# Hybrid encoder step: input tiles normalised in place by ScalarE and transposed as they are, rope ahead of the hidden tiles on VectorE

## What was changed

GpSimd's diagonal matrices and its normalised copies are gone. ScalarE multiplies each x tile, in both layers, by its roots in place at the start of the step at whose end TensorE transposes it, as plain transposes. In the second layer ScalarE waits for the tile's store first, and the slot is given to the load of tile t+3 only after the tile's transpose. In the indexer's chunks VectorE does rope first and takes the hidden tile's halves in the first two quarters of the next step; ScalarE splits it after taking the transposed rows. Those rows of the indexer's chunks now go to the bank out_bank, in a ring of their own. GpSimd lowers a weight slice ahead of the first layer's hidden tile.

```diff
+ROOT_UNITS = {}
+for i_ in range(-1, STEPS + 2):
+    for what, due in (("first", roots_first(i_)), ("ret", roots_ret(i_))):
+        if due is not None:
+            ROOT_UNITS[what, i_] = len(ROOT_UNITS)
+NORM_UNIT = {(l_, t_): ROOT_UNITS["first", step_of(l_ - 1, OUT1, t_) + XLAG] for l_ in range(1, DEPTH) for t_ in range(NT)}
+UNIT_NORM = {unit_: lt_ for lt_, unit_ in NORM_UNIT.items()}
+
...
             if q == TURN_QUARTER:
-                if kind(i) in ("idx", "ret", "att"):
+                if kind(i) in ("ret", "att"):
                     turns.append(("q", i))
...
+IDX_TURN_AT = {("q", g): n for n, g in enumerate(k for k in range(STEPS) if kind(k) == "idx")}
...
+        idx_turns = Ring([out_bank], IDX_TURN_AT, [idx_turned], [idx_turn_taken])
         logits = Ring(logit_banks, LOGIT_AT, logit_full, logit_taken)
         att_logits = Ring([*logit_banks, spare], ATT_LOGIT_AT, att_full, att_taken)
+
+        def turns_of(g):
+
+            return idx_turns if kind(g) == "idx" else turns
...
-                    m = x_before(n)[-1]
-                    if m < NT:
-                        turns.wait_full(sp, ("h", 0, m, 1))
-                    else:
-                        sp.wait_ge(xn_ready, min(m, DEPTH * NT - 1) - NT + 1)
+                    m = min(x_before(n)[-1], DEPTH * NT - 1)
+                    turns.wait_full(sp, ("h", m // NT, m % NT, 1))
...
+            def turn(key, pieces, ring=turns):
+
+                ring.wait_free(pe, key)
                 for n, piece in enumerate(pieces):
-                    ins = nc.tensor.transpose(turns.bank(key)[:, n * P:(n + 1) * P], piece, ident[:])
-                turns.filled(ins, key)
+                    ins = nc.tensor.transpose(ring.bank(key)[:, n * P:(n + 1) * P], piece, ident[:])
+                ring.filled(ins, key)
...
-            def turn_input(t):
-
-                pe.wait_ge(diagonal_ready, t + 1)
-                n = tokens(t)
+            def turn_hidden(l, t):
+                pe.wait_ge(xn_ready, l * NT + t + 1)
                 for u in (0, 1):
-                    key = ("h", 0, t, u)
-                    turns.wait_free(pe, key)
-                    for b in range(4):
-                        k = 4 * u + b
-                        ins = nc.tensor.matmul(turns.bank(key)[:, b * P:(b + 1) * P], xt(t)[0:n, k * P:(k + 1) * P],
-                                               root_diagonal[0:n, t % 2, :], start=True, stop=True)
-                    turns.filled(ins, key)
-
-            def turn_hidden(l, t):
-                if l == 0:
-                    turn_input(t)
-                    return
-                pe.wait_ge(xn_ready, (l - 1) * NT + t + 1)
-                for u in (0, 1):
-                    src = xn(l, t)
+                    src = xt(l * NT + t)
                     turn(("h", l, t, u), [src[:, (4 * u + b) * P:(4 * u + b + 1) * P] for b in range(4)])
...
+                              [src[:, 256:384]]), turns_of(i))
...
+            def normalise(l, t):
+
+                n = l * NT + t
+                if l:
+                    act.wait_ge(rstd_ready, NORM_UNIT[l, t] + 1)
+                    act.wait_ge(x_stored[x_slot(n)], 16 * sum(1 for m in range(NT, n + 1) if x_slot(m) == x_slot(n)))
+                    scale = rstd[:, NORM_UNIT[l, t] % 2, 1:2]
+                else:
+                    act.wait_ge(input_rooted, t + 1)
+                    scale = input_root[:, t % 2, :]
+                nc.scalar.activation(xt(n), xt(n), ACT.Copy, scale=scale).then_inc(xn_ready, 1)
+
             def take_turn(g):
-                turns.wait_full(act, ("q", g))
-                src = turns.bank(("q", g))
+                ring = turns_of(g)
+                ring.wait_full(act, ("q", g))
+                src = ring.bank(("q", g))
...
+            normalise(0, 0)
...
+            normalise(0, 1)
...
             for i in range(-1, STEPS + 2):
-                for l, t in hidden_turns(i - 1):
-                    if l == 0:
-                        split_hidden(l, t)
+                if i < 0:
+                    split_hidden(0, 1)
+                for l, t in hidden_turns(i):
+                    normalise(l, t)
                 if i + 1 < STEPS:
                     if weight_slice(i + 1) is not None:
                         split_weights(weight_slice(i + 1))
@@ -1449,6 +1461,9 @@
                         take_turn(i)
                     if q == TURN_QUARTER and has_cache_turn(i):
                         take_cache(i)
+                    if q == TURN_QUARTER and i >= 0 and kind(i) == "idx":
+                        for l, t in hidden_turns(i - 1):
+                            split_hidden(l, t)
...
                 for l, t in hidden_turns(i - 1):
-                    if l:
+                    if kind(i) == "out":
                         split_hidden(l, t)
...
-            def input_diagonal(t):
+            def input_roots(t):
 
                 s = t % 2
                 pool.wait_ge(x_squared, 2 * t + 2)
@@ -1535,38 +1553,23 @@
                 nc.gpsimd.tensor_scalar(input_mean[:, s, :], q[:, 0:1], q[:, 1:2], EPS, ALU.add,
                                         ALU.add).then_inc(input_summed, 1)
                 pool.wait_ge(input_summed, t + 1)
+                if t >= 2:
+                    pool.wait_ge(xn_ready, t - 1)
                 nc.gpsimd.tensor_tensor(input_root[:, s, :], input_mean[:, s, :], minus_half[:],
                                         ALU.pow).then_inc(input_rooted, 1)
-                if t >= 2:
-                    turns.wait_full(pool, ("h", 0, t - 2, 1))
-                pool.wait_ge(input_rooted, t + 1)
-                nc.gpsimd.tensor_scalar(root_diagonal[:, s, :], ident[:], input_root[:, s, :], None,
-                                        ALU.mult).then_inc(diagonal_ready, 1)
...
-            def norm_x(l, t):
-
-                n = l * NT + t
-                pool.wait_ge(rstd_ready, roots[0])
-                wait_x(pool, n)
-                if t >= xns(l):
-                    pool.wait_ge(h_lo_ready, hidden_half(l, t - xns(l), 1) + 1)
-                else:
-                    pool.wait_ge(value_stored, 16 * NKV * NT * l)
-                nc.gpsimd.tensor_scalar(xn(l, t), xt(n), rstd[:, (roots[0] - 1) % 2, 1:2], None,
-                                        ALU.mult).then_inc(xn_ready, 1)
-
...
                 for l, t in hidden_turns(i - 2):
                     if l:
                         lower_hidden(l, t)
-                if roots_first(i) and roots_first(i)[3] == 2:
-                    l, t, lo, hi = roots_first(i)
-                    norm_x(l + 1, t - XLAG)
                 if input_rows(i) is not None:
-                    input_diagonal(input_rows(i))
-                for l, t in hidden_turns(i - 1):
-                    if l == 0:
-                        lower_hidden(l, t)
+                    input_roots(input_rows(i))
+                if i < 0:
+                    lower_hidden(0, 1)
                 if i + 1 < STEPS and weight_slice(i + 1) is not None:
                     lower_weights(weight_slice(i + 1))
+                for l, t in hidden_turns(i - 1):
+                    if l == 0 and i >= 0:
+                        lower_hidden(l, t)
                 if roots_ret(i) is not None:
                     ret_units.append(roots[0])
                     take_roots(0, 3)
...
                                            src.rearrange("p (h s n) -> p h s n", s=2, n=half)[:, :, ::-1, :], sn,
                                            ALU.mult))
                 if ro >= 2:
-                    turns.wait_full(dve, ("q", ROPE_STEPS[ro - 2]))
+                    turns_of(ROPE_STEPS[ro - 2]).wait_full(dve, ("q", ROPE_STEPS[ro - 2]))
                     if keys_stored_before(g):
                         dve.wait_ge(key_stored[ro % 2], keys_stored_before(g))
                 fence()
...
                     dve.wait_ge(mods_ready, 1)
                 else:
                     dve.wait_ge(half_ready, halves[-1] + 1)
-                    if t >= 2:
-                        dve.wait_ge(h_lo_ready, hidden_half(0, t - 2, 1) + 1)
+                if t >= xns(l):
+                    dve.wait_ge(h_lo_ready, hidden_half(l, t - xns(l), 1) + 1)
+                elif l:
+                    dve.wait_ge(value_stored, 16 * NKV * NT * l)
                 for u in halves:
                     key = ("h", l, t, u)
                     turns.wait_full(dve, key)
...
                         dve.wait_ge(proj_taken, i + 1)
                     unit = mean_squares(t, lo, hi)
                 for l, t in hidden_turns(i - 1):
-                    if l:
+                    if l and kind(i) != "idx":
                         take_hidden(l, t)
                 if kind(i) != "idx":
                     take_group(i)
...
                     if q == 0:
                         for n in passes_here[:half]:
                             count_pass(n)
```

(35 more changed lines are left out.)

## The computation

```python
def rms_norm(x, g):
    xf = x.astype(jnp.float32)
    y = xf * lax.rsqrt(jnp.mean(xf * xf, axis=-1, keepdims=True) + EPS)
    return (y * g.astype(jnp.float32)).astype(x.dtype)
...
def trunk_layer(x, c, pos, w_ada, b_ada, g_pre, w_in, w_out, g_post, past):
    B, T, _ = x.shape
    mod = jax.nn.silu(c) @ w_ada + b_ada
    shift, scale, gate = jnp.split(mod, 3, axis=-1)
    h = rms_norm(x, g_pre) * (1.0 + scale[:, None, :]) + shift[:, None, :]
    q_a, k_a, v_a, gate_a, q_i, k_i, w_i, q_b, k_b, v_b, gate_b = split_cols(h @ w_in)
    ...
    o_a = dsa_attention(q_a, q_i, w_i, pos, k_all, v_all, ki_all)
    ...
    mixed = jnp.concatenate([o_a * jax.nn.silu(gate_a), o_b * jax.nn.silu(gate_b)], axis=-1)
    y = rms_norm(mixed @ w_out, g_post)
    x = x + gate[:, None, :] * y
    return x, (k_a, v_a, k_i, s_new.astype(x.dtype))
```

## Where the time went without the edit

| what | value |
|---|---|
| median of three executions | 1457.58 us |
| the profiled execution, its own time | 1458.35 us |
| its span in the trace | 1456.5 us |
| busy: TensorE, VectorE, ScalarE, GpSimd | 96%, 70%, 54%, 28% |
| 60 to 70 us (first layer, indexer's chunk) | TensorE 9.57 of 10, VectorE 4.72, GpSimd 9.48 |
| 80 to 90 us (the same chunk, later tiles) | TensorE 7.62 of 10, VectorE 9.28, GpSimd 5.49 |
| 720 to 730 us (last chunk of layer one) | TensorE 10.00 of 10, VectorE 6.94 |
| 740 to 760 us (the same chunk, later tiles) | TensorE 18.45 of 20, VectorE 19.69, GpSimd 19.21 |
| 760 to 780 us (first tiles of layer two) | TensorE 12.37 of 20, granted clock 0.74 |
| 780 to 800 us | TensorE 15.33 of 20, granted clock 0.91 |
| transposes of the second layer's hidden tiles | first at 730.3 us, that of the seventh tile ends at 777 us, of the ninth at 793.3 us |

### One profiled run, no edit

How to read it: one execution, slowest core, us unless ns; L and a number is a source line. 1 busy time by engine, 2 the same in 40 slices (tenths; PEclk the granted TensorE clock), 3 DMA queues, 4 the chain that set the end, 5 groups by cost and what they waited for, 6 DMA issues and landing times.

```text
span 1456.5 us, 24555 instructions
## 1 busy us (share of the span) xinstructions
PE 1391.7 (96%) x7663; PEld 1064.9 (73%) x7663; DVE 1012.3 (70%) x2985; ACT 790.7 (54%) x1934; POOL 414.3 (28%) x378
## 2 busy tenths in 40 slices
PE   6989999999999999999997999999999999999996
PEld 2765777788887677668876577878788766766885
DVE  0586889999996555542397889999999655554125
ACT  2555666666315666664453566666631566666432
POOL 3750333433331011001387114433343200100100
PEclk9999999999999999999998999999999999999998
DMA  8734343212232112223252111211222211222324
GB/s 292 232 113 126 94 126 108 66 37 61 57 89 64 43 38 68 80 64 103 95 185 52 27 46 37 64 32 50 61 56 77 68 37 48 71 64 67 109 87 159
DMA packets 125190, 122.05 MB, mean 84 GB/s; under 512 B 33256, under 2 KB 94024, under 8 KB 125064
## 3 DMA queue, kind: packets, MB, share of 16 engines
q1 hardware_dynamic: 124608, 120.36, 27.6%
q10 hardware_dynamic: 456, 0.13, 0.0%
HBM read 93.55 MB, written 26.90 MB: 83 GB/s over the span
## 4 chain that ended last, share of the span: by engine, by line
PE 63%; DVE 27%; issue 4%; DMA 2%; ACT 2%; POOL 1%; DVEq 0%; ACTq 0%; SPq 0%; POOLq 0%
PE proj L969 12%; PE proj L970 12%; PE proj L972 11%; PE turn L948 10%; DVE U L1712 7%; PE logit L996 6%; PE out_bank L1023 5%; PE spare L996 2%; DVE U L1897 2%; DVE probsT_more L1785 1%; DVE probsT_more L1787 1%; DVE by_cos_sin L1656 1%; DVE turned L1667 1%; DVE by_cos_sin L1654 1%; PE spare L934 1%
## 5 line engine op out<-in xcount | busy, mean ns | idle before, releaser
L969 PE MATMUL proj<-w_hi,h_hi 128*128 128x512 f32 (+2 forms) x1440 | 576.8, 401 | 2.6 <-ACT U L1266 1.5
L970 PE MATMUL proj<-w_lo,h_hi 128*128 128x512 f32 (+2 forms) x1440 | 537.1, 373 | 0.0
L972 PE MATMUL proj<-w_hi,h_lo 128*128 128x512 f32 (+2 forms) x1280 | 479.2, 374 | 0.0
L1496 POOL TENSOR_TENSOR w_lo<-w_raw,w_hi 128x512 fp32r<-128x512 f32 (+2 forms) x160 | 203.0, 1269 | 761.5 <-ACT w_hi L1217 761.5
L969 PEld LDWEIGHTS proj<-w_hi,h_hi 128*128 128x128 f32 x1440 | 273.4, 190 | 52.9 <-issue 16.4
L970 PEld LDWEIGHTS proj<-w_lo,h_hi 128*128 128x128 f32 x1440 | 273.7, 190 | 31.0
L972 PEld LDWEIGHTS proj<-w_hi,h_lo 128*128 128x128 f32 x1280 | 241.7, 189 | 37.4
L1712 DVE TENSOR_SCALAR_CACHE_REDUCE U<-score,cand 128x384 bf16<-128x384 f32 x310 | 222.6, 752 | 2.2
L996 PE MATMUL logit<-keys,queries 64*128 64x512 f32 (+4 forms) x454 | 137.3, 542 | 3.3 <-ACT U L1352 2.9
L1332 ACT ACTIVATE probsT_more<-turn 128x512 f32<-128x512 f32 (+3 forms) x156 | 76.1, 490 | 96.1 <-PE turn L948 95.8
L948 PEld LDWEIGHTS turn<-ident,U 128*128 128x128 f32 x600 | 68.3, 141 | 52.0 <-issue 36.9
(11 more groups left out here) (195 smaller groups left out, 2156.6 us busy)
## 6 DMA issues: line engine op xcount, KB each, us to landing
w_raw<-in_w_in_dram SPq DMA_DIRECT2D x80, 256.0 KB, 3.2
probsT_more<-in_w_ada_dram SPq DMA_DIRECT2D x64, 256.0 KB, 4.0
score<-mixed_dram SPq DMA_DIRECT2D x36, 256.0 KB, 2.9
score<-in_w_ada_dram SPq DMA_DIRECT2D x32, 256.0 KB, 4.9
w_raw<-in_w_out_dram SPq DMA_DIRECT2D x32, 256.0 KB, 3.3
U<-in_x_prompt_dram SPq DMA_DIRECT2D x12, 512.0 KB, 4.1
mixed_dram<-U SPq DMA_DIRECT2D x24, 192.0 KB, 2.1
gates_dram<-U SPq DMA_DIRECT2D x18, 256.0 KB, 2.3
```

The source lines that it names most:

```text
L969: nc.tensor.matmul(out, h_hi[:, k, tile], hi, start=(k == 0), stop=False)
L970: ins = nc.tensor.matmul(out, h_hi[:, k, tile], lo, start=False, stop=(t == SAMPLE and k == KT - 1))
L972: ins = nc.tensor.matmul(out, h_lo[:, k, tile], hi, start=False, stop=(k == KT - 1))
L1496: nc.gpsimd.tensor_tensor(w_lo[:, s % WS, 0:w], w_raw[:, n % RAWS, 0:w], w_hi[:, s % WS, 0:w].bitcast(F32), ALU.subtract).then_inc(w_lo_re ...
```

## On the chip

Change in run time: +1.3%.

The changed kernel takes 1477.64 us (median of four executions, 1476.5 to 1478.47) against 1457.82 us before (four executions too): a ratio of 1.0134, 95% interval 1.0122 to 1.0146. It is slower by 19.8 us. The profiled execution has a span of 1475.9 us.

What follows compares the result with a forecast made beforehand. In the first chunk TensorE was taken as nearly full for early tiles, VectorE for later ones; in the passage, a ring per tile. -3.5 + 8 = +4.5 us gave 1462 us, range 1451 to 1471.

Steps and rivals of the forecast that it cites:

- the first term: Indexer's chunk of layer one: cheaper transposes could give 7 us, half likely turning into waits for h_lo or VectorE: minus 3.5 us.
- The gain that was forecast: Indexer's chunk of layer one: eight tiles on TensorE's path save up to 7 us, of which 3.5 us was counted.
- The second term: Passage from layer one's last chunk to layer two: later slot release makes a longer ring, together plus 8 us.
- The first load that waits for a transpose: In the passage, the first gated residual load was to start at 731.5 instead of 727.2 us.
- The period of the ring: In the passage, load, additions, squares, normalisation and transpose: about 9.4 us per tile for tiles 4 to 8, before 6.0.
- the seventh hidden tile: In the passage, this tile was to be transposed at 789 instead of 777 us.
- half won back: After the seventh hidden tile, TensorE no longer waits for rope and GpSimd, so about half the delay is recovered.
- a lower clock in the slack of the passage: The slack in the passage may also lower the clock, as at 760 us; no separate size given.

## Review

### Why the prediction was wrong

The direction was right and the size was not: 1462 us was forecast with a range to 1471, and 1477.6 us was measured. The forecast was a sum of two terms, -3.5 us in the first layer's indexer chunk (its first nine steps) and +8 us in the passage to layer two (16 steps from the sixth tile of layer one's last chunk on).

**The failed step is the first term.** The forecast counted the transposes that got cheaper and expected half of the gain to turn into waits for VectorE or for h_lo, the remainder part of the hidden tile that GpSimd makes. The chunk became 9.5 us longer (81.5 to 91.0 us). The main cause is the order in which two PSUM banks are used, which the forecast did not follow: the hidden tile's two transposed halves fill these banks at the end of a step, and right behind them, at the start of the next, TensorE's turning of a modulation row into columns takes the first of them again, and so waits until VectorE has taken the first half. The change put rope (2.4 us there) ahead of that take. TensorE stood 7.1 us in two such waits, of which the longer, 4.2 us, was followed by about eight microseconds at a granted clock of 0.50 and cost 8.5 us altogether. With only these columns moved to the step's last quarter the kernel took 1464.4 us and not 1477.6, and the chunk 77.0 us. With only the first half taken ahead of rope it took 1469.3 us. With the columns moved, then, the measured time is 2.4 us from the forecast of 1462 us.

**The gain that was forecast exists.** With the columns out of the way the chunk is 4.5 us shorter than before the change, where 3.5 us had been put down for it. Moving the columns does not make it alone: with them in their place and only the first half taken ahead of rope, TensorE was 4.4 us ahead at the eighth tile. Eight plain transposes take TensorE about 0.87 us and eight through the diagonal 1.7 us, so eight tiles save some 6.6 us, and part of it is lost, as forecast: over the chunk TensorE's waits add up to 8.0 us with the columns moved against 6.8 us before the change, and 4.0 us of them are for h_lo. How much of the 4.5 us the transposes alone are worth is not isolated, since some waits of the kernel before (1.0 us for the columns, 1.4 us before a transpose) are gone too, and no run moves the columns in the kernel before. The error was to look only at the work that the change touches, and not at who else takes its turn in the same bank ring.

**The second term hit its size, in part by luck.** The passage became 8.5 us longer (124.3 to 132.8 us), forecast 8. The forecast had the slot of a residual tile freed only by its transpose, so that load, additions, squares, normalisation and transpose form a ring, and that start was read well. The first load that waits for a transpose starts at 742.36 us, which is 731.4 us after taking off the 11.0 us by which the changed kernel is late there; 731.5 was forecast. The period of the ring was put at 9.4 us and is 8.2 to 8.8 us, mainly as loads take 3.1 to 3.9 us and not 4.13 us. So the seventh hidden tile is transposed 9 us late (by 797.0 us, less those 11.0 us, against 777.1 us) and not 12. The forecast then had about half won back, as TensorE would no longer wait for rope and GpSimd. It did wait for rope, 9.1 us in three waits against 10.4 us before the change, and only about 0.4 us of the 9 came back. The two errors nearly cancel.

**Its mechanism was only half told.** The forecast had one ring: load, additions, squares, normalisation, transpose. With only the normalisation moved ahead of the squares that ring is open, and the passage still took 131.1 us and the kernel 1474.7. A second ring of 8 us lies just under the first: VectorE takes a hidden tile only after its wait for the load, the next transpose needs the bank that this take empties, and the load needs that transpose. What both share is that the slot of a residual tile is freed by its transpose, a step later than by a copy. Two kernels with the columns moved, the normalisation ahead of the squares and the same copy by ScalarE, one holding the slot until the transpose and one freeing it after the copy, took 1459.9 and 1447.2 us; the passage 130.9 and 118.9 us. So the late release is the cause of the longer passage, and neither ScalarE's added 1.13 us per tile nor being in place as such. This is shown with the ring over the squares open; the early release with the normalisation behind the squares was not run.

**The clock.** The forecast feared a lower clock in the slack of the passage. It was 0.95 over the passage (742 to 875 us), against 0.94 before (731 to 855 us), so there it took nothing more. It fell where it was not looked for, behind the 2.9 and 4.2 us waits in the first chunk. By "TensorE: Matmul & The Clock Gate" of the Trainium skill, in Part 1, a gate lets either half or all of the clock's pulses through to the array; the stretch at 0.50 with the columns' time going from 1.05 to 1.87 us agrees with that.

**Left open.** About 1.7 us of the loss arise between the first chunk and the passage (608.3 to 610.1 us), in jumps within layer one's fifth to seventh chunk. In every other profiled kernel this stretch takes 608.3 to 608.9 us, so no run ties them to a part of the change. The three kernels with the columns moved and the normalisation ahead of the squares also gain 1.6 us in layer two, and the cause stays open.

### What to carry to other kernels

When work on one engine is reordered, list every user of the rings whose slots that work empties, in the order of the ring: the one that pays may be an unrelated instruction that comes next in turn. A buffer that is overwritten in place is freed by its last reader and not by the copy's end; where its reload is needed soon, write down each ring that closes through the release, on every in-order engine, before putting a price on it, because opening the longest leaves the next one nearly as long. And price a wait on TensorE with the slow stretch behind it: here 4.2 us of wait came with 3.2 us of slow clock, and with the first half taken ahead of rope a wait of 1.8 us still came with 2.5 us.

### What the runs showed of the hardware

- The columns' eight tiny matmuls took 1.05 us at full clock and 1.87 us at a granted clock of 0.50. The clock fell while TensorE stood for 4.2 us, and stayed at 0.50 until about 116 us although TensorE was busy without a gap from 109.6 us on.
- A shorter wait was followed by it too. With only the first half of the hidden tile taken ahead of rope, TensorE stood 0.7 us before 99.03 us and 1.8 us before 101.98 us, and the granted clock was 0.50 from 102 to 108 us. In the kernel before the change a wait of 1.4 us before 90.05 us left it at 1.00.
- Beside GpSimd's 3.07 us copy (742.02 us) in the kernel before, a product of 128x512 on VectorE took 1.60 us (742.29 us) where it takes 0.74 us with GpSimd idle (712.05 us), but an addition of the same size took 0.69 us beside it (744.00 us) as without it (712.90 us). Nor is every product slowed: beside an earlier copy (721.85 us, 2.85 us) one took 0.74 us (723.42 us). "SBUF — State Buffer" of the Trainium skill, in "SBUF: two separate sides", says that a VectorE operation with two SBUF inputs and a GpSimd operation that reads SBUF take turns at a shared pair of ports, each for its whole instruction. The slow product may be a case of it, but it ended 1.2 us before the copy did; the addition, which has two SBUF inputs too, does not show it here, as far as GpSimd's spans can be trusted.
- A float32 transpose of 128x128 costs TensorE 0.11 us in a row of eight (0.87 us); as a product with a diagonal it costs 0.21 us (1.7 us for eight).
